# An ffn kernel for TensorE: the first pair of each ffn stage ordered anew

### Which function is being tuned?

```python
D_MODEL = 1024; SEQ = 256; DEPTH = 2; D_FF = 2816

def swiglu(h, w_in, w_out):
    gate, up = jnp.split(h @ w_in, 2, axis=-1)
    return (jax.nn.silu(gate) * up) @ w_out

# in every layer of both blocks
x = x + 0.5 * swiglu(rmsnorm(x, norm_g), ffn_w_in, ffn_w_out)
x = x + mixer(rmsnorm(x, ...))
x = x + 0.5 * swiglu(rmsnorm(x, norm_g2), ffn_w_in2, ffn_w_out2)
```

### Which lines change?

Five things are changed.

- Stage 0 has two pairs, at chunks 4 and 7, in place of three.
- T3 is made by the accumulating DMA in all pairs; before, VectorE made it in the first pairs of stages 0, 1, 3 and 7.
- SyncE issues the next plain chunk's load (and in stages 1, 3, 7 that of the first output weights) ahead of the blocks of a stage's first pair. In stage 0 the blocks go out two at a time behind later chunks.
- The sums of x are added ahead of chunk 0's splits. Their low parts, which VectorE made between the two gated halves before the pair, come one at a time inside the pair. The sums of blocks T1 and T4 are placed anew there too.
- In a first pair TensorE does the pending output product (`second(pending)`) ahead of T2 in place of behind T1, and the output weights and the turned h of that product are split ahead of the pair.

```diff
@@ -75,7 +75,7 @@
 
 
 
-PAIRED = {f: (2, 5, 8) for f in (0, 1, 2, 3, 4, 7)}
+PAIRED = {f: (2, 5, 8) if f else (4, 7) for f in (0, 1, 2, 3, 4, 7)}
 PAIRS = [(f, c) for f in range(8) for c in PAIRED.get(f, ())]
 
 
@@ -109,7 +109,7 @@
 
 
 OPN, PDN, USED = _count_operands()
-T3_BY_POOL = [p for p, (f, c) in enumerate(PAIRS) if c != PAIRED[f][0] or f in (2, 4)]
+T3_BY_POOL = [p for p, (f, c) in enumerate(PAIRS)]
 PAIR_CHUNKS = {N0[S_FFN[f]] + c + i for f, c in PAIRS for i in range(2)}
 
 
@@ -466,34 +466,10 @@
                 out(m_of(f, c), g.raw_out[:], w_out[c])
 
             here = p < len(PAIRS) and PAIRS[p][0] == f and not (p and next_pair_early(p - 1))
-            if here:
-                if s:
-                    sp.wait_ge(g.x_new, 4 * X[s - 1] + 1)
-                block(p, 0)
-                block(p, 1)
             todo, all_units = 0, units(f)
             for at, (form, c) in enumerate(all_units):
                 before = all_units[at - 1][0] if at else None
-                after = all_units[at + 1][0] if at + 1 < len(all_units) else None
-                if form == "N":
-                    if before == "S":
-                        i += 1
-                        chunk(i)
-                        w_out_chunk(c - 1)
-                        todo = c
-                        continue
-                    if c == 0 and after == "S":
-                        w_out_chunk(0)
-                        todo = 1
-                    while todo < c:
-                        w_out_chunk(todo)
-                        todo += 1
-                    if c == 0 and here:
-                        block(p, 3)
-                        block(p, 2)
-                    i += 1
-                    chunk(i)
-                else:
+                if form == "S":
                     while todo < c:
                         w_out_chunk(todo)
                         todo += 1
@@ -503,6 +479,27 @@
                     w_out_chunk(c)
                     todo = c + 1
                     p += 1
+                    continue
+                i += 1
+                if before == "S":
+                    chunk(i)
+                    w_out_chunk(c - 1)
+                    todo = c
+                    continue
+                while todo < c:
+                    w_out_chunk(todo)
+                    todo += 1
+                chunk(i)
+                if here and f == 0 and c in (1, 2):
+                    for which in ((0, 1), (3, 2))[c - 1]:
+                        block(p, which)
+                elif c == 0 and 2 in PAIRED.get(f, ()):
+                    w_out_chunk(0)
+                    todo = 1
+                    if here:
+                        sp.wait_ge(g.x_new, 4 * X[s - 1] + 1)
+                        for which in (0, 1, 3, 2):
+                            block(p, which)
             while todo < NCH:
                 w_out_chunk(todo)
                 todo += 1
@@ -841,7 +838,7 @@
         last.then_inc(g.prod, 1)
 
     def summed(i):
-        pe.wait_ge(g.ss_lo, 4 * j + i + 1)
+        pe.wait_ge(g.ss_lo, 4 * j + (2, 1, 3, 4)[i])
         return g.sah[i], g.sal[i]
 
     pe.wait_ge(g.xt_lo, 16 * u + 16)
@@ -850,10 +847,13 @@
     pe.wait_ge(g.h, 22 * f + 2 * q + 2)
     product(y, x(1, 0), B21)
     turn(q)
+    if c == PAIRED[f][0]:
+        second(pending)
     product(a, summed(A_S2), T2)
     pe.wait_ge(g.st_cp, p + 1)
     product(z, summed(A_S1), T1)
-    second(pending)
+    if c != PAIRED[f][0]:
+        second(pending)
     pe.wait_ge(g.st_c, 7 * p + 1)
     product(y, summed(A_S3), T3)
     pe.wait_ge(g.st_c, 7 * p + 2)
@@ -1041,7 +1041,7 @@
 def act_x_sum(g, act, f, i):
 
     j = list(PAIRED).index(f)
-    act.wait_ge(g.sa_raw, 4 * j + i + 1)
+    act.wait_ge(g.sa_raw, 4 * j + 4)
     act.wait_ge(g.prod, PDN[N0[S_FFN[f]]])
     act.e.activation(g.sah[i], g.sa_raw_of(i).rearrange("p (k n) -> p k n", k=KT // 2), ACT.Copy).then_inc(g.ss_hi, 1)
 
@@ -1049,7 +1049,7 @@
 def dve_x_sum(g, dve, f, i):
 
     j = list(PAIRED).index(f)
-    dve.wait_ge(g.ss_hi, 4 * j + i + 1)
+    dve.wait_ge(g.ss_hi, 4 * j + (2, 1, 3, 4)[i])
     dve.e.tensor_tensor(g.sal[i], g.sa_raw_of(i).rearrange("p (k n) -> p k n", k=KT // 2), g.sah[i].bitcast(F32),
                         ALU.subtract).then_inc(g.ss_lo, 1)
 
@@ -1106,13 +1106,16 @@
     def pair(p, q, pending):
         c, n = PAIRS[p][1], N0[s] + PAIRS[p][1]
         act_block(g, act, p, T2)
-        turn(pending)
-        weights_out(pending)
-        act_block(g, act, p, T1)
+        if c != PAIRED[f][0]:
+            turn(pending)
+            weights_out(pending)
+            act_block(g, act, p, T1)
         act.wait_ge(g.prod, PDN[n] + 1)
         if p:
             act.wait_ge(g.silu, 22 * PAIRS[p - 1][0] + 2 * PAIRS[p - 1][1] + 4)
         act.e.activation(g.p1s, g.tr[1][:], ACT.Copy).then_inc(g.st_cp, 1)
+        if c == PAIRED[f][0]:
+            act_block(g, act, p, T1)
         act_block(g, act, p, T3)
         act.wait_ge(g.st_c, 7 * p + 1)
         act.wait_ge(g.rstd, 2 * R[s] + 1)
@@ -1152,18 +1155,23 @@
         elif after == "S":
             p = PAIRS.index((f, c + 1))
             act_block(g, act, p, B11)
-            if pending is not None:
+            if before == "S":
+                weights_out(c - 2)
+                act_block(g, act, p, B21)
+                read(0)
+                turn(c - 2)
+            elif c + 1 == PAIRED[f][0]:
+                weights_out(c - 1)
+                read(0)
+                act_block(g, act, p, B21)
+                turn(c - 1)
+                for i in (A_S2, A_S1, A_S3, A_S4):
+                    act_x_sum(g, act, f, i)
+            else:
                 turn(pending)
                 weights_out(pending)
-            elif before == "S":
-                weights_out(c - 2)
-            act_block(g, act, p, B21)
-            read(0)
-            if before == "S":
-                turn(c - 2)
-            if c == PAIRED[f][0] - 1:
-                for i in range(4):
-                    act_x_sum(g, act, f, i)
+                act_block(g, act, p, B21)
+                read(0)
             read(1)
             pending = c - 1
         elif pending is not None or before == "S":
@@ -1223,19 +1231,33 @@
     def pair(p, q, pending):
         c, n, first_one = PAIRS[p][1], N0[s] + PAIRS[p][1], PAIRS[p][1] == PAIRED[f][0]
         a, y, z = g.bank[0], g.bank[1], g.tr[1]
+        def gate0():
+            dve.wait_ge(g.prod, PDN[n] + 2)
+            dve.wait_ge(g.st_cp, p + 1)
+            dve.wait_ge(g.h, 22 * f + 2 * q + 2)
+            dve.e.tensor_tensor(g.silu0, y[:], g.p1s, ALU.add).then_inc(g.st_c, 1)
+
         dve_block(g, dve, p, T2)
-        dve_block_sum(g, dve, p, T1)
-        turn(pending)
-        weights_out(pending)
-        dve_block(g, dve, p, T1)
-        dve.wait_ge(g.prod, PDN[n] + 2)
-        dve.wait_ge(g.st_cp, p + 1)
-        dve.wait_ge(g.h, 22 * f + 2 * q + 2)
-        dve.e.tensor_tensor(g.silu0, y[:], g.p1s, ALU.add).then_inc(g.st_c, 1)
+        if first_one:
+            dve_x_sum(g, dve, f, A_S2)
+            dve_block_sum(g, dve, p, T4)
+            gate0()
+            dve_block_sum(g, dve, p, T1)
+            dve_x_sum(g, dve, f, A_S1)
+            dve_block(g, dve, p, T1)
+            dve_x_sum(g, dve, f, A_S3)
+        else:
+            dve_block_sum(g, dve, p, T1)
+            turn(pending)
+            weights_out(pending)
+            dve_block(g, dve, p, T1)
+            gate0()
         dve_block(g, dve, p, T3)
         dve.wait_ge(g.prod, PDN[n] + 3)
         dve.wait_ge(g.st_c, 7 * p + 1)
         dve.e.tensor_tensor(g.p1s, a[:], g.p1s, ALU.add).then_inc(g.st_c, 1)
+        if first_one:
+            dve_x_sum(g, dve, f, A_S4)
         dve_block(g, dve, p, B22)
         dve.wait_ge(g.prod, PDN[n] + 4)
         dve.wait_ge(g.st_c, 7 * p + 2)
@@ -1285,24 +1307,30 @@
         elif after == "S":
             p = PAIRS.index((f, c + 1))
             dve_block(g, dve, p, B11)
-            if pending is not None:
-                turn(pending)
-                weights_out(pending)
-            dve_block_sum(g, dve, p, T3)
-            dve_block_sum(g, dve, p, T2)
-            dve_block(g, dve, p, B21)
-            if before == "S":
-                weights_out(c - 2)
-                dve_block_sum(g, dve, p, T4)
-                turn(c - 2)
+            if c + 1 == PAIRED[f][0]:
+                weights_out(c - 1)
                 read(0)
+                dve_block(g, dve, p, B21)
+                turn(c - 1)
+                dve_block_sum(g, dve, p, T3)
+                read(1)
+                dve_block_sum(g, dve, p, T2)
             else:
-                read(0)
-                dve_block_sum(g, dve, p, T4)
-            if c == PAIRED[f][0] - 1:
-                for i in range(4):
-                    dve_x_sum(g, dve, f, i)
-            read(1)
+                if before != "S":
+                    turn(pending)
+                    weights_out(pending)
```

(18 more changed lines are left out.)

### What did one profiled run look like?

One profiled execution on the slowest core, in us unless ns is written; L12 is line 12 of the kernel. 1 busy time (PEld: TensorE's weight loads), 2 busy tenths in 40 slices (PEclk: granted clock), 3 DMA queues, 4 the chain that ended last, 5 costly groups with the idle time before them and its releaser, 6 DMA issues. The chain is left out here.

```text
span 2157.5 us, 26237 instructions
## 1 busy us (share of the span) xinstructions
PE 2058.4 (95%) x10275; PEld 1713.5 (79%) x10275; DVE 1544.1 (72%) x1792; ACT 1145.0 (53%) x1419; POOL 89.5 (4%) x127
## 2 busy tenths in 40 slices
PE   6999999899999999989999999999999999998999
PEld 4787988688778788868877879888888788876787
DVE  6986596988798676688869866654455555767985
ACT  6554525555555467664555544453455444765553
POOL 1000000000000000000000000007000000000000
PEclk8999999999999999999999999999999999989999
DMA  7664426577466343557746643677637654215662
GB/s 239 195 214 145 152 84 214 188 232 224 137 195 207 130 155 98 189 202 224 234 147 195 195 156 131 203 224 214 178 121 178 209 196 159 74 45 176 195 215 79
DMA packets 229260, 374.68 MB, mean 174 GB/s; under 512 B 18654, under 2 KB 125578, under 8 KB 229136
## 3 DMA queue, kind: packets, MB, share of 16 engines
q1 hardware_dynamic: 218784, 351.56, 47.7%
q0 software_dynamic: 9408, 19.63, 5.4%
q10 hardware_dynamic: 944, 1.79, 0.3%
HBM read 371.38 MB, written 1.57 MB: 173 GB/s over the span
## 5 line engine op out<-in xcount | busy, mean ns | idle before, releaser
L585 DVE TENSOR_TENSOR w_lo_<-raw_in,w_hi_ 128x2048 fp32r<-128x2048 f32 (+1 forms) x261 | 409.5, 1579 | 158.5 <-ACT w_hi_ L575 158.3
L560 PE MATMUL bank<-w_hi_,xt_hi_ 128*128 128x512 f32 x1072 | 433.1, 404 | 10.5 <-DVE h_tok L1273 7.3
L562 PE MATMUL bank<-w_hi_,xt_lo_ 128*128 128x512 f32 x1072 | 419.9, 392 | 0.0
L561 PE MATMUL bank<-w_lo_,xt_hi_ 128*128 128x512 f32 x1072 | 418.9, 391 | 0.0
L575 ACT ACTIVATE w_hi_<-raw_in 128x2048 fp32r<-128x2048 f32 (+1 forms) x261 | 344.1, 1337 | 79.8 <-DMA raw_in<-ffn_w_in 32.7
L1003 DVE TENSOR_TENSOR w_lo_<-arena,w_hi_ 128x2048 fp32r<-128x2048 f32 x126 | 288.1, 2286 | 30.1 <-ACT w_hi_ L995 30.1
L1221 DVE TENSOR_TENSOR wo_lo_<-raw_out,wo_hi_ 128x2048 fp32r<-128x2048 f32 x80 | 183.4, 2293 | 165.6 <-ACT wo_hi_ L1104 165.4
L995 ACT ACTIVATE w_hi_<-arena 128x2048 fp32r<-128x2048 f32 x126 | 237.9, 1906 | 42.8 <-DVE arena L1029 41.4
L560 PEld LDWEIGHTS bank<-w_hi_,xt_hi_ 128*128 128x128 f32 x1072 | 202.4, 189 | 52.9 <-DVE h_tok L1273 8.7
L562 PEld LDWEIGHTS bank<-w_hi_,xt_lo_ 128*128 128x128 f32 x1072 | 201.9, 188 | 43.8
L561 PEld LDWEIGHTS bank<-w_lo_,xt_hi_ 128*128 128x128 f32 x1072 | 202.7, 189 | 37.3
(11 more groups left out here) (437 smaller groups left out, 3507.9 us busy)
## 6 DMA issues: line engine op xcount, KB each, us to landing
raw_in<-ffn_w_in SPq DMA_DIRECT2D x208, 512.0 KB, 5.6
raw_out<-ffn_w_out SPq DMA_DIRECT2D x88, 1024.0 KB, 4.9
arena<-ffn_w_in SPq DMA_DIRECT2D x72, 1024.0 KB, 6.0
raw_in<-hg_w_in SPq DMA_DIRECT2D x16, 1024.0 KB, 5.2
raw_in<-fox_w_in SPq DMA_DIRECT2D x16, 1024.0 KB, 5.4
arena<-ffn_w_in POOLq DMA_DIRECT2D x14, 1024.0 KB, 12.7
raw_in<-conv_w_in SPq DMA_DIRECT2D x12, 1024.0 KB, 5.1
raw_in<-hg_w_out SPq DMA_DIRECT2D x4, 1024.0 KB, 5.0
```

Source lines behind the costliest of these rows:

```text
L560: mm(o, xt_hi[:, k, tok], wh(k)[:, 0:w], start=first, stop=False)
L561: mm(o, xt_hi[:, k, tok], wl(k)[:, 0:w], start=False, stop=False)
L562: last = mm(o, xt_lo[:, k, tok], wh(k)[:, 0:w], start=False, stop=end)
L585: dve.e.tensor_tensor(g.piece(g.wl, n, half, k), raw, g.piece(g.wh, n, half, k).bitcast(F32), ALU.subtract).then_inc(g.w_lo, 4 if k is Non ...
```

### How fast was the old version?

| what | value |
|---|---|
| time, median of 3 runs | 2160.43 us (2158.84 to 2162.03) |
| profiled execution: time / span | 2158.78 us / 2157.5 us |
| TensorE matmul busy | 2058.4 us (95%) |
| VectorE busy | 1544.1 us (72%) |
| ScalarE busy | 1145.0 us (53%) |
| granted TensorE clock, mean | 0.986 |
| accumulating load of T3, 14 issues on GpSimd's queue, 1024 KB each | 12.7 us from issue to landing, median |
| load of one pair block, 72 issues on SyncE's queue, 1024 KB each | 6.0 us from issue to landing, median |

### Faster or slower?

New time over old: 1.0086, so slower.

| | before | after |
|---|---|---|
| time, median | 2161.23 us (4 runs) | 2180.44 us (4 runs, 2175.84 to 2181.73) |
| ratio | | 1.0086, 95% interval 1.0068 to 1.0104 |
| profiled execution: time / span | 2158.78 / 2157.5 us | 2175.84 / 2174.2 us |
| TensorE busy | 2058.4 us | 2064.4 us |
| VectorE busy | 1544.1 us | 1517.6 us |

The account below looks back on a forecast made before the run. TensorE, busy 95% of the span, was taken to bound the kernel except at first pairs. Gains of 17 us (stages 1, 2, 3, 4, 7) and 11 us (stage 0), less 2 us for late T3, gave 26 us: 2134 us, range 2119 to 2150.

Parts of the forecast that it names:

- Both old waits go, since VectorE's work is taken from before the second gated half.: First pairs: moving about 10 us of VectorE work removes the 27.0 us wait before B21; stage 0's chunk 1 gains too.
- VectorE has no slack in the pair: T1's low part comes 1 us sooner in stage 1, with a gap of 3 us before it on TensorE.: First pair: T1's low half, ready at 414.8 us, comes only about 1 us sooner, after a TensorE gap of about 3 us.
- "What is won is that the pending output product is done by then.": First pairs: TensorE finishes the pending output product, 24 matmuls or about 5.4 us, before T1's low half is ready.
- The 17 us counted for stages 1, 2, 3, 4 and 7: Forecast gain at first pairs: 4 us for each of stages 1, 3, 7 and 2.5 us for stages 2 and 4.
- The clock.: After the old wait before B21, granted clock 0.59 from 405 to 411 us loses another 2.5 to 3 us.
- Stage 0 gains 11 us.: Stage 0: chunk 1 gains 6 us of wait and 3 of clock, its pair 5; the dropped pair costs 2.7 us.
- T3 lands late in stages 1, 3 and 7, 2 us in all.: Stages 1, 3, 7: blocks load behind two other loads and the accumulating load takes 12.7 us, costing 2 us.
- T3's sum off VectorE is a gain.: Stages 0, 1, 3 and 7: T3's sum, 2.28 us an operation, leaves VectorE, helping remove the wait for the second half.
- The strongest way to a slower kernel: T3 lands some 10 us late in stages 1, 3, 7; each loses 8 us, stage 0 suffers likewise: 2170 us; slower 0.08.

### Why was the prediction wrong?

The forecast was 26 us faster; the kernel is 19 us slower. The main cause is the new order of the work in and ahead of a stage's first pair: with the old order put back and all the rest of the change kept, the kernel took 2163.5 us in place of 2180.4. In the first pair VectorE sets the pace, and the new order puts the sum for T2, its high part on ScalarE, its low part, the sums for T4 and T1, T1's high part and T1's low part behind one another, and behind the gated half. VectorE stands 2.1 and 1.5 us in each of six pairs for ScalarE, and in stage 2 T1's low part comes 17.1 us behind the gated half in place of 10.1 us. With only T4's sum moved into the first of VectorE's two gaps and a split of x ahead of the second, the kernel took 2165.8 us.

**Both old waits go, since VectorE's work is taken from before the second gated half.** Right. The wait before product B21 fell from 27.0 to 1.8 us over the six stages, and chunk 1 of stage 0 no longer waits 6.3 us for its load nor runs at half clock behind it. But that work did not vanish. The operations named as moved (T3's and T4's sums and the four splits of x) come to 6.9 us in the trace and not 10; with T2's sum, which moved too, they are 9.1 us. Only T3's sum left VectorE. T2's, T4's and T1's sums and two splits now stand between the half and T1's low part.

**VectorE has no slack in the pair: T1's low part comes 1 us sooner in stage 1, with a gap of 3 us before it on TensorE.** Right for stage 1 (TensorE starts T1 at 414.05 us in place of 414.95, after a wait of 3.9 us). But it was not carried to stages 2 and 4, where the accumulating load had taken T3 off VectorE before and nothing was left to win: there the same order delays T1 by 3.3 us, once the later start of the stage is taken off (609.1 against 604.6 us, less 1.2). They were counted as 2.5 us faster each and are 5.1 and 5.3 us slower; with the old order put back they took 189.9 and 189.0 us, as before (189.3 and 189.6).

**"What is won is that the pending output product is done by then."** This step failed. A lead on the engine that waits is no gain unless the engine that it waits for gets ahead too. TensorE gave it back: in each of the six stages a later output product waited 2.9 to 3.8 us for VectorE, 19.2 us in all. With the output product back behind T1 on TensorE and nothing else changed, the kernel took 2178.4 us: no gain from the 5.5 us of lead per stage can be seen. The 17 us counted for stages 1, 2, 3, 4 and 7 measured as 15 us lost in the profile.

**The clock.** The forecast charged the old wait for the slow clock behind it, 2.5 to 3 us, and not the new one. In stage 1 the product behind the wait for T1 ran at a granted clock of 0.50 and took 5.2 us for 12 matmuls in place of 2.8. The later output product took 7.2 us there behind a wait of 3.8 us, but 5.6 us in stage 0 behind one of 3.0 us. The Trainium skill's page "TensorE: Matmul & The Clock Gate", part 1, "What's actually happening", names the same two levels, 1.2 and 2.4 GHz, the lower one after idling; the traces agree.

**Stage 0 gains 11 us.** It gained none in the changed kernel (213.5 us both). The loads by need and the rest bring 7 us, as the kernel with the old order put back shows (206.5 us), and the new order takes them back: 3.6 us before T1 and 2.4 of slow clock, 3.0 us at a later output product. The dropped pair, charged with 2.7 us, costs nothing that stands out: the kernel before with that alone took 2162.6 us, beside 2161.5.

**T3 lands late in stages 1, 3 and 7, 2 us in all.** The size was about right for the changed kernel: VectorE waits 0.2 us for it in stage 1 and 2.4 us in stage 7, none in 3. Stage 7 also holds the one large loss that is not shown to be the order's: it is 4.1 us slower than before, and with the old order it was slower still (333.8 us against 331.3). The late landing costs much more with the old order (VectorE stood up to 10.3 us for it, and TensorE 13.9 us before B21): stages 1, 3 and 7 were 3.1, 2.0 and 6.6 us slower than before with it, which more than uses up the 7 us that stage 0 won.

**T3's sum off VectorE is a gain.** True of VectorE alone: cutting that sum down to one column, with no load in its place, took the kernel from 2159.0 to 2151.0 us. The accumulating load in its place, alone, made it 10.6 us slower, as chunk 1's load landed later beside it (TensorE's waits at chunk 1 rose from 7.3 to 27.4 us).

The strongest way to a slower kernel, as forecast, was T3 landing 10 us late. That didn't happen; the loss came without it. How the loss divides between the two gaps and the sums and splits that now stand behind the gated half is open: closing the larger gap, and 0.6 us of the smaller, gave back 14.6 of 19.2 us by the medians, but 7.0 of 16.7 us between the two profiled executions. The main cause doesn't hang on it, since both are the order's.

The Trainium skill's page "Perfetto Trace Analysis", "Optimization Strategy", says that a kernel may have several regimes with a different most-contended engine in each. The traces agree: TensorE is busy 95% of the span of the kernel before and VectorE 72%, yet from 583 to 613 us VectorE is busy 29.80 of 30 us and TensorE 25.70:

```profile
583.00:613.00 30.00, 25.70 (x109) 20.45 (x108) 29.80 (x22) 17.46 (x16) 0.00 (x0) 0.94 0.36 129
```

### What carries over to other kernels?

Before crediting a move that takes away a wait, follow the engine that was waited for to the next point where the two meet: if it gets there no sooner, the wait has only moved, and each new wait may cost the slow clock again. On an engine without slack, order operations so that none follows directly on a partner's answer to the one before it; an independent sum placed in one such gap and a small split in another made the kernel here 14.6 us faster. Count each stage by itself, since a part of the change that is already there in some stages brings them none of its gain and all of its price.

### What did the runs show of the hardware?

- The accumulating load of 1024 KB takes 12.3 to 13.1 us from issue to landing, the plain load of one block of the same size 5.9 to 6.8 us (medians of the eight traces). In the kernel before, four more of the former, and nothing else, made ScalarE's wait for the next chunk's load 7.7 in place of 2.2 us in stage 1.
- The clock also fell behind two shorter waits close together. In stage 2 before, TensorE waited 2.13 us before B21 and 2.17 us before the turn of h, with 12 matmuls between them; the granted clock from 600 to 606 us is 0.72:

```profile
595.05 0.50 PE L838 MATMUL bank<-w_hi_,xt_hi_ 128*128 128x512 f32 x1 [2.13 <-DVE h_tok L1273]
600.24 0.66 PE L884 MATMUL tr<-ident,h_tok 128*128 128x128 f32 x4 [2.17 <-DVE ht_lo_ L1216]
600.00:606.00 6.00, 5.76 (x20) 4.65 (x21) 6.00 (x5) 4.59 (x5) 0.00 (x0) 0.72 0.40 135
```
